# Spreading the mixing of tiles 3 to 8 over 167 expert batches, streaming the routing of tile 3, and issuing the first tile's loads first

## The edit

Three things are changed. The number of batches between the segments of a tile was 14 from tile 2 on; now it is 14 for tile 2, 28 for tile 3, 32 for tiles 4 and 5, and 25 for tiles 6 to 8, with one or two batches behind a segment. The experts of tile 3 are now chosen during the mixing too, beginning at batch 100, with its keys streamed like those of tiles 1 and 2; the routing with resident keys begins with tile 4. And the queue of SyncE issues the first tile's loads ahead of the sample's expert indices, gates and rows. The rest of the diff renames buffers by parity and adjusts the waits to three streamed tiles.

```diff
-        h2d = nc.dram_tensor("h2d", [3, P, DM], F32).ap()
+        h2d = nc.dram_tensor("h2d", [4, P, DM], F32).ap()
...
-        CP_SEGS = lambda n: (1, 3, 5, 7, 9, 11, 13, 15) if n == 1 else (0, 1, 2, 3, 4, 5, 7, 8, 9, 11, 12, 13, 14, 15)
-        B_OF = lambda n: 8 + 14 * (n - 2) if n > 1 else 0
+        SINGLE, PAIRED = (0, 1, 2, 3, 4, 5, 7, 8, 9, 11, 12, 13, 14, 15), (1, 3, 5, 7, 8, 9, 11, 13, 15)
+
+
+        def batches(n, seg):
+
+            if n == 1:
+                return seg % 2
+            if n < 4:
+                return (n - 1) * (seg in SINGLE)
+            return 2 if n < 6 or seg in PAIRED else 1
+
+        B_OF = lambda n: sum(batches(m, seg) for m in range(1, n) for seg in range(NSEG))
         B_MIXED = B_OF(NT + 1) + 2
...
-        MID = (1, 2)
-        M_START = {1: 14, 2: 40}
+        MID = (1, 2, 3)
+        M_START = {1: 14, 2: 40, 3: 100}
...
         LATE = MID[-1] + 1
-        SUM_BANK = lambda n: 0 if n >= LATE and n % 2 else 6
+        ODD = lambda n: (n - LATE + 1) % 2
+        SUM_BANK = lambda n: 0 if n >= LATE and ODD(n) else 6
...
-                            x_in(n)
+                            if n == MID[-1]:
+                                x_in(n)
                             sp.dma_start(o["yp"][(n - 2) * P:(n - 1) * P, :], yout[:, :]).then_inc(sem("y_stored"), 16)
 
+                tile_in(1)
                 sp.dma_start(eidxs[0][:, 0:NSLOT // 2], eidx_d[:, :]).then_inc(sem("route_in"), 16)
                 sp.dma_start(gps[0][:, 0:NSLOT // 2], gate_d[:, :]).then_inc(sem("route_in"), 16)
                 h2p_in(0, range(2))
-                tile_in(1)
...
-                        if seg in CP_SEGS(n):
+                        for _ in range(batches(n, seg)):
                             cp(b)
                             b += 1
```

More of the change, by code:

```diff
@@ L1553, in _ @@
                 x_out(NT)
-                for name, times in (("k_stored", NT + 1), ("v_stored", NT + 1), ("f_stored", NT + 1), ("xmid_stored", NT + 1), ("state_stored", 6), ("m_h2_stored", 2)):
+                for name, times in (("k_stored", NT + 1), ("v_stored", NT + 1), ("f_stored", NT + 1), ("xmid_stored", NT + 1), ("state_stored", 6), ("m_h2_stored", 3)):
                     sp.wait_ge(sem(name), 16 * times)
-                sp.dma_start(xs[LATE % 2][:, :], xmid[(LATE - 1) * P:LATE * P, :]).then_inc(sem("xm_in"), 16)
+                sp.dma_start(xs[ODD(LATE)][:, :], xmid[(LATE - 1) * P:LATE * P, :]).then_inc(sem("xm_in"), 16)
                 for i in range(PAIRS):
@@ L1561, in _ @@
                     if n + 2 <= NT:
-                        sp.dma_start(xs[n % 2][:, :], xmid[(n + 1) * P:(n + 2) * P, :]).then_inc(sem("xm_in"), 16)
+                        sp.dma_start(xs[ODD(n)][:, :], xmid[(n + 1) * P:(n + 2) * P, :]).then_inc(sem("xm_in"), 16)
                     sp.dma_start(o["yp"][(n - 1) * P:n * P, :], yout[:, :]).then_inc(sem("y_stored"), 16)
@@ L1898, in mid @@
                         if n > 1:
-                            act.wait_ge(sem("y_stored"), 32)
+                            act.wait_ge(sem("y_stored"), 16 * n)
                         act.activation(yout[:, :], x_even[:, :], ACT.Square, accum_out=ss2m[:, :]).then_inc(sem("m_sq"), 1)
@@ L2006, in front @@
                         prev(act, sem("h2T_mm"), m)
-                        own.mark(act.activation(xh[:, :], xs[n % 2][:, :], ACT.Square, accum_out=ss2[:, :]))
+                        own.mark(act.activation(xh[:, :], xs[ODD(n)][:, :], ACT.Square, accum_out=ss2[:, :]))
                         own.after()
@@ L2094, in finish @@
                         dve.wait_ge(sem("gate_in"), 16)
-                    if n in (0, 1):
+                    if n + 1 in MID:
                         dve.wait_ge(sem("m_h2_stored"), 16 * (n + 1))
@@ L2101, in finish @@
                     if n:
-                        dve.tensor_tensor(yout[:, :], yout[:, :], xs[n % 2 if n >= LATE else 0][:, :], ALU.add).then_inc(sem("y_ready"), 1)
+                        dve.tensor_tensor(yout[:, :], yout[:, :], (xs[ODD(n)] if n >= LATE else x_even)[:, :], ALU.add).then_inc(sem("y_ready"), 1)
                     else:
@@ L2288, in front @@
                         dve.wait_ge(sem("rs2"), m + 1)
-                        dve.tensor_scalar(xh[:, :], xs[n % 2][:, :], rs2[:, 0:1], None, ALU.mult).then_inc(sem("x_normed"), 1)
+                        dve.tensor_scalar(xh[:, :], xs[ODD(n)][:, :], rs2[:, 0:1], None, ALU.mult).then_inc(sem("x_normed"), 1)
                     for c in range(4):
@@ L2324, in _ @@
                     own.after()
-                    dve.tensor_tensor(yout[:, cols], yout[:, cols], xs[NT % 2][:, cols], ALU.add).then_inc(sem("y_last"), 1)
+                    dve.tensor_tensor(yout[:, cols], yout[:, cols], xs[ODD(NT)][:, cols], ALU.add).then_inc(sem("y_last"), 1)
 def kernel(**x):
```

## The computation

```python
x = x + gate1 * W_out(concat[SSD(h), FoX(h), ChunkMLP(h)])     # h  = RMSNorm(x)*(1+scale1)+shift1
x = x + gate2 * PEER(h2)                                        # h2 = RMSNorm(x)*(1+scale2)+shift2
# peer, for one block of tokens
q = (hb @ wq).reshape(-1, 8, 2, 128)
s = einsum('nhid,hikd->nhik', q, keys)
top_s, top_i = top_k(s, 16)
cand = top_s[:, :, 0, :, None] + top_s[:, :, 1, None, :]
best_s, best_pos = top_k(cand, 16)
eidx = take_along_axis(cidx, best_pos)
g = softmax(best_s)
act = gelu(einsum('nhkd,nd->nhk', u_tab[eidx], hb))
out = einsum('nhk,nhkd->nd', g * act, v_tab[eidx])
```

## Where the time went without the edit

| What | Value |
|---|---|
| Time, median of three runs | 3736.38 us |
| Profiled execution: its time, its span | 3743.4 us, 3741.7 us |
| Granted TensorE clock, mean over the span | 0.689 |
| Busy: TensorE, VectorE, ScalarE, GpSimd | 60%, 59%, 29%, 36% |
| DMA moved, mean rate over the span | 1287.85 MB, 344 GB/s |
| DMA of the software queue (the gathers): MB, share | 1140.92 MB, 74.8% |
| Rate in slices 7 to 15 of 40 (561 to 1403 us) | 303 323 255 314 319 288 293 330 290 GB/s |
| Rate in slices 20 to 39 (1777 to 3648 us) | 385 to 424 GB/s |
| Chain that ended last: DMA, TensorE, VectorE | 41%, 15%, 13% |

### Profiler output for the unedited kernel

How to read it: one execution, slowest core, us unless ns; L and a number is a source line. 1 busy time by engine, 2 the same in 40 slices (tenths; PEclk the granted TensorE clock), 3 DMA queues, 4 the chain that set the end, 5 groups by cost and what they waited for, 6 DMA issues and landing times.

```text
span 3741.7 us, 34345 instructions
## 1 busy us (share of the span) xinstructions
PE 2237.8 (60%) x11119; PEld 925.6 (25%) x11119; DVE 2217.1 (59%) x5415; ACT 1101.8 (29%) x3443; POOL 1359.6 (36%) x1192
## 2 busy tenths in 40 slices
PE   5889994666668776245465456446445645654333
PEld 3477752443534343011110111011011101101000
DVE  1311404696796655359668657856865875686444
ACT  1121213434334443132322332232233223223222
POOL 0000002323223332344444544544444454445553
PEclk7799995777876777557576567566656655765555
DMA  8434218868877878999999999999999999999998
GB/s 315 144 118 135 71 43 303 323 255 314 319 288 293 330 290 287 401 423 388 385 423 423 423 424 420 415 421 422 417 419 420 420 417 417 423 415 416 424 423 359
DMA packets 231028, 1287.85 MB, mean 344 GB/s; under 512 B 39360, under 2 KB 48512, under 8 KB 90560
## 3 DMA queue, kind: packets, MB, share of 16 engines
q0 software_dynamic: 156672, 1140.92, 74.8%
q1 hardware_dynamic: 74176, 144.74, 11.2%
HBM read 1252.98 MB, written 32.59 MB: 344 GB/s over the span
## 4 chain that ended last, share of the span: by engine, by line
DMA 41%; PE 15%; DVE 13%; issue 5%; POOL 5%; ACT 5%; SPq 0%; POOLq 0%; ACTq 0%; DVEq 0%
DMA more<-in_uv,eidx 23%; DMA ring<-in_uv,eidx 16%; PE bank L1638 7%; DVE ring L2071 4%; PE bank L1719 3%; DVE more L2071 3%; POOL ring L1596 2%; POOL more L1596 2%; ACT dg L1891 2%; ACT wt L1886 2%; PE bank L1812 1%; PE bank L1672 1%; DMA kh<-wk_d 1%; DMA h2p<-h2d 1%; PE bank L1769 1%
## 5 line engine op out<-in xcount | busy, mean ns | idle before, releaser
L1596 POOL DMA_INDIRECT ring<-in_uv,eidx x874 | 1040.4, 1190 | 1571.8 <-PE bank L1638 1333.2
L2071 DVE CUSTOM_DVE_ANT_0 ring<-ring,h2p 128x1024 f32<-128x1024 f32 x874 | 1061.9, 1223 | 726.1 <-DMA ring<-in_uv,eidx 688.5
L1638 PE MATMUL bank<-ring,dg 128*32 128x512 f32 x3496 | 716.7, 906 | 945.2 <-ACT dg L1891 932.9
L1882 ACT ACTIVATE ge<-dots 128x2 f32<-128x2 f32 x544 | 110.6, 203 | 1936.8 <-DVE dots L2071 1936.3
L1638 PEld LDWEIGHTS bank<-ring,dg 128*32 128x32 f32 x3496 | 82.5, 129 | 1458.8 <-ACT dg L1891 1413.6
L1596 POOL DMA_INDIRECT more<-in_uv,eidx x214 | 262.2, 1225 | 278.7 <-PE bank L1638 238.5
L2071 DVE CUSTOM_DVE_ANT_0 more<-more,h2p 128x1024 f32<-128x1024 f32 x214 | 260.2, 1222 | 158.4 <-DMA more<-in_uv,eidx 157.6
L1638 PE MATMUL bank<-more,dg 128*32 128x512 f32 x856 | 184.6, 950 | 283.2 <-ACT dg L1891 283.2
L1832 PE MATMUL bank<-wk,h2T 128*128 128x512 f32 x384 | 317.1, 929 | 0.0
L1891 ACT ACTIVATE dg<-four,wt 128x32 f32<-128x32 f32 x1088 | 290.0, 313 | 17.8
L1886 ACT ACTIVATE wt<-ge,gp 128x1 f32<-128x1 f32 x1088 | 261.0, 287 | 17.8
(11 more groups left out here) (502 smaller groups left out, 2822.7 us busy)
## 6 DMA issues: line engine op xcount, KB each, us to landing
wout<-in_w_ada SPq DMA_DIRECT2D x10, 2048.0 KB, 11.6
kh<-wk_d SPq DMA_DIRECT2D x32, 512.0 KB, 6.6
ring<-in_uv,eidx POOLq DMA_INDIRECT x874, 12.4
win<-in_w_in SPq DMA_DIRECT2D x1, 10288.0 KB, 35.4
wout<-in_w_out SPq DMA_DIRECT2D x2, 4096.0 KB, 20.9
wqp<-in_wqT SPq DMA_DIRECT2D x16, 512.0 KB, 4.2
wk_d<-wkp SPq DMA_DIRECT2D x16, 512.0 KB, 2.9
wk<-wk_d SPq DMA_DIRECT2D x16, 512.0 KB, 36.8
```

The source lines that it names most:

```text
L1596: pool.indirect_dma_start(slot(at), None, a["uv"], bass.IndirectOffsetOnAxis(eidxs[n % 2][:, k:k + 1], 0)).then_inc(sem(f"landed{SLOT(at)} ...
L1638: mm = pe.matmul(bank[bk][at, :], dg[:, SLOT(sl), :], slot(sl)[:, DM + 512 * c:DM + 512 * c + 512], start=(k < GROUPS(n)), stop=(k >= SLOT ...
L1882: own.mark(act.activation(ge[:, sl:sl + BATCH], dots[:, sl:sl + BATCH], ACT.Gelu_apprx_tanh))
L2071: ins = dve.tensor_tensor_reduce(u, u, h2p[:, g, :], 1.0, 0.0, ALU.mult, ALU.add, dots[:, SLOT(at):SLOT(at) + 1])
```

## Timing with the edit

Change in run time: +1.5%.

The changed kernel takes 3788.45 us (median of four runs, 3787.9 to 3800.08) against 3735.36 us before; the ratio is 1.0149, 95% interval [1.0125, 1.0172]. It is 53 us slower. The profiled execution of the changed kernel took 3800.08 us, 12 us above its median, so a difference of about 10 us between its trace and another is not evidence by itself.

A forecast was written before the change was run, and what follows sets the result against it. The prediction took gathers against DMA transfers as the bound behind the mixing, and the chain of mixing steps as pacing the mixing, leaving DMA idle. Sum: 3736 - 100 + 20 - 10 = 3646 us, range 3590 to 3705.

The forecast's parts named there:

- the gain of 100 us forecast from filling idle DMA time: In tiles 3 to 8 of the mixing, moved batches fill two thirds of the idle DMA time, saving 100 us.
- what is saved behind the mixing: Behind the mixing, 83 batches of gathers at 5.05 us each are taken away, 419 us.
- the earlier loads of the first tile: At the start, the first tile's load, 19.5 us on the chain behind ten issues, saves about 10 us if issued first.
- how long the DMA stood idle: In tiles 3 to 8 of the mixing, some 132 us of idle DMA time, near 150 us with the routed tiles.
- a round of six buffers at 5.4 us a batch: In the mixing, six slots with a landing as short as 8.8 us take 16.1 us for three batches, 5.4 us each.
- the routing costs 20 us, the transfer of its keys: During the mixing, tile 3's routing reads its 8.4 MB of keys once more, adding about 20 us.
- 31 us for each routing in the mixing: In the mixing, five tiles took 583 us with two routings, about 31 us a routing beyond 5 x 104.
- The rival it named: In the mixing, added batches cost 6 us instead of 5.05, adding 79 us: 3825 us; chance of slower 0.09.

## Afterwards

### Why the prediction was wrong

The kernel became 53 us slower, where 90 us less were forecast. The main cause of the slowdown: the expert routing of tile 3 now runs between the batches of tile 5's mixing, and it costs 48 us there. Without this routing the changed kernel took 3740.7 us in place of 3788.5 us, about as much as the kernel before (ratio 1.0013). Behind the mixing the same routing had cost nothing that shows: with one routing more or less, that stretch moves 415 or 413 GB/s.

Of the miss of some 143 us this routing is the smaller part, 28 us (48 in place of the 20 that were counted for it). The larger part is the gain of 100 us forecast from filling idle DMA time, which did not come: with its loads some 7 us earlier the kernel without this routing was still 5 us slower than the kernel before.

Point by point:

- **Right: what is saved behind the mixing.** 83 batches at 5.05 us, 419 us, were forecast. The stretch behind the mixing became 417 us shorter.
- **Right in kind: the earlier loads of the first tile.** 10 us were forecast; the first tile's output projection starts 7.2 us earlier in the trace of the changed kernel.
- **Right: how long the DMA stood idle.** Some 132 to 150 us were read for tiles 3 to 8; the shares of the trace before give 144 us (one minus the share, times the length, summed over the tiles).
- **Wrong: that the moved batches fill two thirds of this time, for 100 us.** Without the routing of tile 3, the spread filled some 30 us of it, and each moved batch kept the DMA busy for 5.5 us in place of the 5.02 us behind the mixing, which took this back. In time, a moved batch cost 427 / 83 = 5.14 us in tiles 3 to 8 and saved 5.02 us behind them. The reason is the ring of six buffers. With eight buffers in the mixing and the rest as changed, the time fell from 3788.5 to 3726.3 us; halving the output projection's weights to make the room changed nothing in tiles 6 to 8 by itself. With eight buffers and without the routing the kernel took 3659.8 us, 76 us less than before, with 83 us of the idle time filled and 5.1 us of busy time a batch: the gain the forecast was after, under conditions that this change does not have. The kernel before was not run with eight buffers, so how much of the 76 us it would gain without any spread is open. The number for the right reading was in the prediction: it put a round of six buffers at 5.4 us a batch at the least, which is already more than the 5.05 us behind the mixing, and yet counted on the idle time being filled.
- **Wrong: that the routing costs 20 us, the transfer of its keys.** The 20 us are 8.4 MB at the rate behind the mixing; at the 308 GB/s read in the mixing they would be 27 us. But the transfer by itself hardly counts: without the 16 key loads of 512 KB the kernel took 3785.4 us, no difference that can be told. Without the searches alone it took 3777.5 us; without the whole routing, 3740.7 us. In the traces the routing is two chains side by side in the order of the same engines as the batches, keys and scores on TensorE and searches on VectorE. A nearer size was in the forecast: it had worked out 31 us for each routing in the mixing, and then used only the transfer. Even that was low, since it counted two routings in tiles 3 to 7, and in the trace before the keys of the first were already being used at 713 us, in tile 2.
- **The rival it named came nearer, by luck.** The way to the slower side was 79 us for added batches at 6 us each and 20 us for the keys, in all 3825 us. The added batches cost about 10 us more than they saved (5.14 against 5.02 us) and the routing 48 us: one term was far too large and the other too small.

Waiting for the store of tile 1's output, 15.5 us in the chain of tile 5, looked like a third of the routing's cost. With a buffer that makes this wait unnecessary, tile 5 still took 253 us in place of 258, and the kernel was no faster (3798.4 us): the chain waited longer for other transfers instead. How the 48 us divide among the routing's parts is therefore not a sum, since taking one away uncovers another, and is not settled; which order of the parts would be cheapest stays open.

The page Perfetto Trace Analysis of the Trainium skill, section Optimization Strategy, says that the same gap, repeated through a stretch on the engine that should be saturated, can mean that there is too little memory for the next tile's buffers. The runs agree: the DMA share of tile 7 was 0.92 with six buffers and 1.01 with eight. The same page, section Identifying the Most-Contended Engine, advises against judging the DMA by its occupancy. That agrees too: a share of 0.89 went with 346 GB/s in the mixing, 17% below the 415 GB/s at a share of 1.00 behind it. But with eight buffers tile 7 moved only 385 GB/s at a share of 1.01, so not all of the 17% was room.

### What to carry to other kernels

Before moving work from a saturated stretch into one with idle time, work out what one unit costs there with the buffers that this stretch has, and compare it with what it costs where it is; idle time of a resource is no gain while the round of its buffers is what leaves it idle. Count the resource's busy time for one unit as well: here idle time was filled, but each unit kept the DMA busy for longer than it had behind the mixing. Count also what has to come along: here the routing that the moved batches forced into the mixing had been free behind the gathers and cost 48 us in front of them. And where leaving out one wait of a busy stretch brings nothing, leave out the whole block before calling the block cheap.

### What was not expected

- Beside the gathers, the longest kinds of wait in the chain of the routed tile were keys (33 us in all) and the store (15.5 us). Taken away one at a time, they gave 3 us and nothing. The searches, 61 us of VectorE's time, gave 11 us.
- More buffers and no routing saved 129 us together, 19 us more than the 48 and 62 us that they saved alone.
- At a full share the DMA rate in the mixing is lower than behind it (385 GB/s at 1.01 in tile 7 with eight buffers, against 415 GB/s at 1.00 before, behind the mixing). The mixing also loads and stores the tiles' own smaller rows between the gathers; no run shows whether that is why.
